# Low parts of the down-projection weights computed on GpSimd instead of VectorE

## What was changed

The subtraction that makes a weight's low part in the down projection moves from `down_low` on VectorE to a loop on GpSimd after its gate/up work, 77 operations of 128x512 in order of t. It counts on a new semaphore `dn_wlo`, and `dn_lo` now counts activations' low parts alone. TensorE waits for both; the loads into the ring wait for `dn_wlo`, and from the last product's steps on also for the weight sum.

```diff
-        a_sum, b_sum, dn_hi, dn_lo = (sem(n) for n in ("a_sum", "b_sum", "dn_hi", "dn_lo"))
+        a_sum, b_sum, dn_hi, dn_lo, dn_wlo = (sem(n) for n in ("a_sum", "b_sum", "dn_hi", "dn_lo", "dn_wlo"))
...
             for t in range(RING, LAST):
-                sp_.wait_ge(dn_lo, 2 * (t - RING) + 1)
+                sp_.wait_ge(dn_wlo, t - RING + 1)
+                if (t - RING) // TURNS == M3:
+                    sp_.wait_ge(a_sum, a_made(LAST + (t - RING) % TURNS))
                 load_down(t)
...
             turn(TURNS - 2, 1)
             turn(TURNS - 1, 0, last=True)
+            for t in range(LATE):
+                w = weights_of(t)
+                pool.wait_ge(dn_hi, highs(t, 0))
+                pool.tensor_tensor(w[:, 1, :], w_down(t), w[:, 0, :], ALU.subtract).then_inc(dn_wlo, 1)
...
-                pe.wait_ge(dn_lo, lows(t))
+                pe.wait_ge(dn_lo, t + 1)
+                if t < LATE:
+                    pe.wait_ge(dn_wlo, t + 1)
                 w, x = weights_of(t), bHL[t % RING]
...
                 if t >= LAST + RING:
-                    act.wait_ge(dn_lo, 2 * LAST)
+                    act.wait_ge(dn_lo, LAST)
+                    act.wait_ge(dn_wlo, LAST)
...
                     if (before := b_sum_before(t)) is not None:
-                        dve.wait_ge(dn_lo, 2 * before + 2)
+                        dve.wait_ge(dn_lo, before + 1)
...
             def down_low(t):
-                if t < LATE:
-                    dve.wait_ge(dn_hi, highs(t, 0))
-                    w = weights_of(t)
-                    nc.vector.tensor_tensor(w[:, 1, :], w_down(t), w[:, 0, :], ALU.subtract).then_inc(dn_lo, 1)
                 dve.wait_ge(dn_hi, highs(t, 1))
                 x = bHL[t % RING][:, :, 0:SUB if t >= LAST else HALF]
                 nc.vector.tensor_tensor(x[:, 1, :], act_of(t), x[:, 0, :], ALU.subtract).then_inc(dn_lo, 1)
```

More of the change, by code:

```diff
@@ L415, in highs @@
             return 2 * t + 1 + part if t < LATE else LATE + t + 1
-        def lows(t):
-            return highs(t, 1)
         def wait_act(engine, b, k):
@@ L651, in load_down @@
                         sp_.wait_ge(dn_hi, 2 * TURNS * M1)
-                        sp_.wait_ge(dn_lo, 2 * TURNS * M1)
+                        sp_.wait_ge(dn_lo, TURNS * M1)
+                        sp_.wait_ge(dn_wlo, TURNS * M1)
                     sp_.dma_start(a7[:, k, :], d["w_dn"][1, k, :, :]).then_inc(ff_full[t % RING], 16)
```

## What the kernel has to compute

```python
h2 = rmsnorm(x, norm2_g)                                   # D_MODEL = 1024
x = x + (jax.nn.silu(h2 @ w_gate) * (h2 @ w_up)) @ w_down   # D_FF = 2816
y = rmsnorm(x, final_norm_g)
```

## Baseline

| what | before |
|---|---|
| time, median of 3 | 1461.43 us |
| profiled execution | 1464.54 us, span 1462.4 us |
| TensorE matmul busy | 1351.9 us (92%) |
| VectorE busy | 828.0 us (57%) |
| ScalarE busy | 506.8 us (35%) |
| GpSimd busy | 458.2 us (31%) |
| first, last matmul of the down steps | start 1200.1 and 1448.5 us |

### Profiler output for the unedited kernel

One profiled execution on the slowest core, in us unless ns is written; L12 is line 12 of the kernel. 1 busy time (PEld: TensorE's weight loads), 2 busy tenths in 40 slices (PEclk: granted clock), 3 DMA queues, 4 the chain that ended last, 5 costly groups with the idle time before them and its releaser, 6 DMA issues. The chain is left out here.

```text
span 1462.4 us, 24002 instructions
## 1 busy us (share of the span) xinstructions
PE 1351.9 (92%) x9462; PEld 1261.4 (86%) x9462; DVE 828.0 (57%) x1258; ACT 506.8 (35%) x882; POOL 458.2 (31%) x290
## 2 busy tenths in 40 slices
PE   6979998799999897799879999999999989999987
PEld 4758798688888664799879999999999989999987
DVE  5793124566665433614694555434445547989975
ACT  3412212455655522301242222222222224544452
POOL 1261222434333101277454444444444410000000
PEclk9989999899999899889989999999999999999998
DMA  7011000200003443363112222222122249757503
GB/s 233 2 47 59 29 30 4 71 1 19 1 15 134 173 137 130 134 199 111 38 37 83 78 76 80 74 80 83 64 74 74 89 163 368 267 195 232 194 1 123
DMA packets 66970, 146.33 MB, mean 100 GB/s; under 512 B 7778, under 2 KB 15330, under 8 KB 66178
## 3 DMA queue, kind: packets, MB, share of 16 engines
q1 hardware_dynamic: 66882, 145.12, 29.3%
HBM read 122.54 MB, written 22.55 MB: 99 GB/s over the span
## 5 line engine op out<-in xcount | busy, mean ns | idle before, releaser
L855 POOL TENSOR_TENSOR ws<-wraw,ws 128x1024 fp32r<-128x1024 f32 x54 | 134.3, 2488 | 189.3 <-ACT ws L1481 189.3
L898 PE MATMUL ps<-bHL,aHL 128*128 128x272 f32 x616 | 179.3, 291 | 10.9 <-DVE bHL L2570 10.9
L900 PE MATMUL ps<-bHL,aHL 128*128 128x272 f32 x616 | 178.7, 290 | 0.0
L899 PE MATMUL ps<-bHL,aHL 128*128 128x272 f32 x616 | 177.9, 289 | 0.0
L898 PEld LDWEIGHTS ps<-bHL,aHL 128*128 128x128 f32 x616 | 117.6, 191 | 12.5 <-DVE bHL L2570 12.4
L2431 DVE TENSOR_TENSOR bufP<-bufP,ps 128x544 f32<-128x544 f32 x66 | 47.5, 721 | 138.1 <-PE ps L900 135.2
L1481 ACT ACTIVATE ws<-wraw 128x1024 fp32r<-128x1024 f32 x55 | 58.3, 1061 | 171.3 <-PE ps L900 168.7
L900 PEld LDWEIGHTS ps<-bHL,aHL 128*128 128x128 f32 x616 | 117.4, 191 | 0.0
L899 PEld LDWEIGHTS ps<-bHL,aHL 128*128 128x128 f32 x616 | 117.1, 190 | 0.0
L855 POOL TENSOR_TENSOR ws<-wsum,ws 128x1024 fp32r<-128x1024 f32 x22 | 64.2, 2920 | 69.7 <-ACT ws L1481 69.7
L890 POOL TENSOR_TENSOR rt<-ms,mhalf 128x3 f32<-128x3 f32 (+1 forms) x3 | 3.1, 1041 | 263.4 <-DVE ms L2599 263.4
(11 more groups left out here) (359 smaller groups left out, 4666.9 us busy)
## 6 DMA issues: line engine op xcount, KB each, us to landing
araw<-in_w_dn SPq DMA_DIRECT2D x121, 256.0 KB, 3.5
wraw<-in_w_gu SPq DMA_DIRECT2D x44, 512.0 KB, 3.6
cp<-in_cache SPq DMA_DIRECT2D x64, 272.0 KB, 4.6
ab<-acts SPq DMA_DIRECT2D x34, 272.0 KB, 5.1
raw<-in_w_out SPq DMA_DIRECT2D x16, 512.0 KB, 4.3
acts<-bufC SPq DMA_DIRECT2D x22, 272.0 KB, 2.1
x<-in_x SPq DMA_DIRECT2D x4, 1088.0 KB, 6.1
x<-x2s SPq DMA_DIRECT2D x8, 544.0 KB, 6.5
```

The source lines that it names most:

```text
L855: pool.tensor_tensor(w[:, 1, :], w_source(j), w[:, 0, :], ALU.subtract).then_inc(cw_lo, 1)
L898: nc.tensor.matmul(out, wh, xh, start=start, stop=False)
L899: nc.tensor.matmul(out, wh, xl, start=False, stop=False)
L900: return nc.tensor.matmul(out, wl, xh, start=False, stop=stop)
```

## A guess before measuring

VectorE, standing still while GpSimd subtracts, was taken to hold up TensorE in the down projection: 16 us over four products plus 6 in the last, about +22 us, giving 1483 us, range 1466 to 1497.

## Timing with the edit

The kernel now needs 1.2% more time.

The kernel became slower: 1482.22 us (median of 4 runs, 1478.66 to 1487.77) against 1462.38 us for the kernel before on the same chip. The ratio is 1.0123, with a 95% interval of 1.0101 to 1.0145, about 18 us or, by the medians, 20 us. The profiled execution was the longest of the four (1487.77 us, span 1486.0), and its gate/up stage began 2.3 us later than in the trace before (first weight's low part at 722.8 us against 720.5). This happens ahead of everything that the change touches and is not read as its effect.

What follows compares the result with a forecast made beforehand.

Steps and rivals of the forecast that it cites:

- Reading the exclusion from the trace before: Gate/up stage: beside GpSimd's 2.67 us subtraction, VectorE's SBUF sum takes 3.42 us instead of 1.23, so VectorE stands still meanwhile.
- The ceiling of the gain: Down projection, independent engines: only TensorE's idling returns, 0.9 us of 1304 to 1380, 5.8 of 1380 to 1420, few more.
- The step of 3.2 us: VectorE's step in products with two-term sums: 3 x 0.64 + 1.25 = 3.2 us; TensorE's step takes 3.0.
- Four products lose alike: Second, fourth, fifth, sixth products: VectorE 40 us against TensorE's 33; ring absorbs part, third recovers some, leaving 16 us.
- The last product's own 6 us: Last product, already held by VectorE: its own 11 weights add 11 x 0.6 = 6 us.

## Review

### Why the prediction was right, and where its steps missed

**The main cause.** A GpSimd subtraction and a VectorE operation that takes both inputs from SBUF don't run at the same time, so moving 77 subtractions to idle GpSimd gave VectorE 0.55 us each of its busy time and took 0.9 us each from it, in a stage where VectorE has little time to spare. What shows it: with the weights' low parts left out on all engines the kernel took 1458.7 us; with 77 GpSimd subtractions put beside that, on a buffer of their own and with no other engine waiting for them, 1481.2 us, and VectorE's busy time in the down projection rose from 176.7 to 245.2 us for the same operations. The change as a whole took 1482.2 us against 1462.4 before. The forecast of 1483 us rested on this exclusion, and that step held; several of its sizes did not.

**Reading the exclusion from the trace before: right.** The forecast took it from one pair in the gate/up stage, where a sum that takes VectorE 1.23 us took 3.42 behind a GpSimd subtraction. In the down projection one of VectorE's three operations of a step is held up in the same way: in six steps of the fourth product the weight sum, 1.78 us instead of 0.69, in others the activation's low part, 1.8 instead of 0.72. The Trainium skill says the same in "SBUF — State Buffer", section "SBUF: two separate sides": GpSimd and a VectorE operation with two SBUF inputs share a pair of ports that the first one holds for its whole instruction. The traces agree with that, and in both directions: GpSimd's operation, 1.27 us at its shortest, takes 1.62 in the regular step because it first waits for VectorE, and 3.0 us when it meets the first of two accumulations of 2.43 us (two in one row, 5.85 us instead of the 4.98 of before):

```profile
1310.69 5.85 DVE L2584 TENSOR_TENSOR x<-x,part 128x2176 f32<-128x2176 f32 x2 [0.65 <-ACT part L1487]
...
1311.26 3.00 POOL L890 TENSOR_TENSOR aHL<-araw,aHL 128x512 fp32r<-128x512 f32 x1 [1.79 <-ACT aHL L1487]
```

**The ceiling of the gain: right.** The forecast let independent engines win back only what TensorE idled, some 6 us. With the subtractions gone from VectorE and done by nobody the kernel was 0.5% faster, 6 us by the medians (1458.7 against 1464.7 us) and 7 by the ratio.

**The step of 3.2 us: too long.** The forecast added 1.25 us for GpSimd to three operations of VectorE (it called this half of GpSimd's operation; half of the 2.67 us that it had read would be 1.34). The stall was 1.78 - 0.70 = 1.08 us: GpSimd's operation spends part of its 1.62 us waiting for VectorE, and only the rest keeps VectorE from its next one. The step came to 2.97 us, just within TensorE's 3.0. So a two-term product no longer falls behind step by step; VectorE merely stops gaining. Before, a step took it 2.47 us, and the half microsecond won in each paid for the 4.98 us of two accumulations. Now almost nothing pays for them, and they take 5.85 us.

**Four products lose alike: wrong in its parts.** Taking as marks the copies of each finished product out of PSUM, which ScalarE issues, the delay against the kernel before grew by these amounts (profiled executions):

| stretch | mark before, us | mark after, us | growth of the delay, us |
|---|---|---|---|
| first matmul of the stage | 1200.1 | 1203.7 | (starting point) |
| first product | 1235.44 | 1240.29 | 1.3 |
| second | 1268.27 | 1276.16 | 3.0 |
| third | 1301.12 | 1308.13 | -0.9 |
| fourth | 1335.44 | 1348.29 | 5.8 |
| fifth | 1368.28 | 1384.87 | 3.7 |
| sixth | 1400.90 | 1418.12 | 0.6 |
| last product and the end | 1462.4 | 1486.0 | 6.4 |

The forecast was that the second, fourth, fifth and sixth product, whose weights and activations are both sums, fall behind alike and lose 16 us. The six products lose 13.5 us together, of which some 9 us are idling of TensorE and the rest its slower clock (see below), and the third recovers a little, as forecast. The sixth loses almost nothing, though it was counted among the four; no run isolates why. The fourth is the dearest. At its end VectorE used to be early enough to wait 2.21 us for the next weights from DRAM unnoticed. That load is issued only after VectorE's last activation sum of the fourth product, so now it is later too: VectorE has no lead, the wait of 3.13 us at 1339.38 is the chain itself, and TensorE stands 2.6 us behind it. The forecast had no term for this.

Nor had it one for ScalarE. TensorE's waits after the change, from 1195 us on (total, number of times, longest):

```profile
PE ps L902 <- DVE bHL L2574: 16.8, 6, 6.2
PE ps L902 <- ACT part L1487: 6.3, 4, 1.9
```

Before the change the first was 10.9 us and the second did not occur. At the end of a product TensorE now waits 1.1 to 1.9 us for ScalarE's copies out of PSUM. ScalarE works in order, and ahead of the copies stand high parts that wait for VectorE's sums (1.78 us ahead of the copies at 1384.87).

**The last product's own 6 us: right in size.** The forecast was 11 x 0.6 us of delay. The end lost 6.4 us, of which 2.5 us are matmuls at a lower clock (49.3 us busy instead of 46.8) and the rest is idling. With only the last 11 subtractions back on VectorE the kernel took 1477.15 us, 5 us less than the whole change, and TensorE idled 5 us less in this stretch.

**What the sum left out.** TensorE's clock. The forecast counted only idle time, but the same 1922 matmuls were also busy for 252.6 us instead of 245.0, so that 7.6 us of the 20 to 21 are a lower granted clock and some 13 us are idling. This is not peculiar to the one profiled execution: over whole executions the granted clock has a median of 0.954 in the four after the change and of 0.959 in 20 of the kernel before. Windows of the kernel after, around the end of the fourth product:

```profile
1334.00:1338.00 4.00, 4.00 (x35) 4.00 (x34) 2.25 (x3) 1.24 (x2) 2.05 (x2) 1.00 0.30 88
1338.00:1342.00 4.00, 1.87 (x15) 1.64 (x14) 2.62 (x3) 1.29 (x2) 1.68 (x1) 1.00 1.00 298
1342.00:1346.00 4.00, 3.54 (x17) 3.54 (x18) 4.00 (x5) 1.92 (x3) 2.50 (x2) 0.61 1.05 402
1346.00:1350.00 4.00, 2.22 (x16) 2.03 (x16) 4.00 (x6) 2.27 (x5) 0.51 (x1) 0.93 1.04 383
1350.00:1354.00 4.00, 4.00 (x22) 4.00 (x22) 3.60 (x3) 1.67 (x4) 2.96 (x1) 0.61 0.40 145
1354.00:1358.00 4.00, 4.00 (x35) 4.00 (x33) 4.00 (x3) 0.47 (x1) 2.98 (x2) 1.00 0.55 195
```

After a pause (1.87 us busy of 4) the granted clock averages 0.61 in the next row, which is mostly the lower of the two levels, 1.2 GHz, and 17 matmuls fill 3.54 us; the same follows the next pause, with 22 matmuls in 4 us where 35 fit at full clock. That GpSimd's work as such lowers the clock does not show: from 1303 to 1336 us GpSimd was busy for 16.9 us of 33, and the granted clock was 1.00. So that the total of 1483 us came out within 1 us of the measured 1482.2 is luck in part, as two misses cancel: some 13 us of idling where 22 were forecast, and a slower clock that wasn't forecast.

**The other engine's latency and the counter.** With the subtraction back on VectorE under the new counter and waits the kernel took 1464.94 us, as before the change (0.9994). That a weight's low part takes longer on GpSimd did not hold TensorE up: in the trace after the change it was ready ahead of the activation's low part in all 77 steps, by 0.3 us or more, and from the second product on at least 2.0 us before TensorE's first matmul of its step. None of TensorE's waits ends with GpSimd. At the start of the stage, where the first matmul came 3.6 us later (2.3 of them lost ahead of the stage), TensorE waited for VectorE's low part, which took 1.38 us instead of 0.72 beside GpSimd's first two operations. The loads into the ring do wait for GpSimd; what that costs lies within the difference between the change (1.0123) and the kernel with GpSimd's work unattached, where no load waits for it (1.0091, interval up to 1.0127), and the runs don't settle whether it is there.

### What to carry to other kernels

Before work is moved from VectorE to idle GpSimd, look in the trace for a place where both run: if VectorE operations with two SBUF inputs stretch there, part of GpSimd's operation is paid in VectorE's time. In this kernel 0.55 us given away came back as 0.9 us; that the move pays where VectorE has the slack, or where GpSimd's share is the smaller, follows from this but was not run. The slack to count is not that of a single step but the lead that the steps build up (here 0.5 us a step before the change and almost none after), since the rare long operations (the accumulations, the wait for a new kind of load) live on it.

### What the runs showed of the hardware

- The stall depends on the operands. In the gate/up stage before the change, VectorE's sum with one input in PSUM (the memory that TensorE writes) keeps its 0.72 us inside a GpSimd subtraction (1058.16 to 1060.57 us), while one with both inputs in SBUF took 3.42 us instead of 1.23. In the down projection all of VectorE's frequent operations are of the second kind.

```profile
1058.16 2.41 POOL L855 TENSOR_TENSOR ws<-wraw,ws 128x1024 fp32r<-128x1024 f32 x1 [3.70 <-ACT ws L1481]
...
1058.50 0.72 DVE L2431 TENSOR_TENSOR bufP<-bufP,ps 128x544 f32<-128x544 f32 x1 [0.21 <-DVE bufD L2431]
```

- The wait shows as busy time on both engines: an operation's length in the profile holds the time in which it stood still (1.78 us for 0.69 of work). Work taken off VectorE can make its busy time rise, here from 219.0 to 243.0 us in the down projection.
- Pauses of TensorE cost more than their length where its clock falls behind them. After the change pauses of 2.6 and 1.8 us around 1340 and 1348 us were each followed by a row with a granted clock of 0.61 (1342 to 1346 and 1350 to 1354 us); one of 1.9 us at 1384 us was not (1.00 from 1380 to 1420 us). In all, the down projection's matmuls were busy 7.6 us longer than before the change.
